# The first norm of a one-core inference step: tokens on partitions instead of channels

### Which function is being tuned?

```python
def rms_norm(x, w):
    xf = x.astype(jnp.float32)
    xf = xf * lax.rsqrt(jnp.mean(xf * xf, axis=-1, keepdims=True) + RMS_EPS)
    return xf.astype(x.dtype) * w

def gdn_mixer(x, s0, conv_buf, norm_w, w_in, conv_w, a_log, dt_bias, out_norm_w, w_out):
    proj = rms_norm(x, norm_w) @ w_in
    ...
    qkv, new_buf = causal_dwconv(qkv, conv_buf, conv_w)
```

### What does the change do?

Tokens stay on partitions for the norm. ScalarE and VectorE square `x_tok` with a sum along the row (ScalarE the sample tokens, block 1 and half of block 0; VectorE the other half), ScalarE takes the roots of all three columns of sums, VectorE the reciprocals, and the two engines scale the token rows by the inverse root into `x_unit`. TensorE turns the scaled rows block by block, and the norm weight is applied as ScalarE (high part) and VectorE (low part) read the turned block from PSUM. The raw tokens, which the residual needs, are turned as well: blocks 0 and 1 ahead of everything, the sample tokens behind unit 0. The convolution rows are loaded in four segments on partitions (4 x 28 and 4 x 19 rows), so that 8 and 11 wide transposes take the place of 32 and 44 narrow ones; they are placed between the lanes of unit 0 and behind it. Unit 0's split goes by halves, the low part of the second by GpSimd. The loads are put in another order, and the identity, block 1 and the norm rows are issued by ScalarE. The helper that would multiply columns of zeros on TensorE (`busy`) has a loop of zero passes. In the diff, cut to its core, most removed lines are left out; they stand in the kernel above.

```diff
+        x_unit = space.take(3, D)
...
+        GSEG, GBLK, GROW = 4, 8, NB * GP + GW
+        FSEG, FBLK, FROW = 4, 11, NB * FP + FW
+        g_rows = space.take(GBLK, P, parts=GSEG * GROW)
+        f_rows = space.take(FBLK, P, parts=FSEG * FROW)
...
+        TOKENS = ((0, P), (1, P), (2, TS))
+        RAW_BANK, NORM_BANK, G_BANK, F_BANK, LAST_RAW_BANK = (4, 5, 6, 7), 3, (1, 3), (4, 5), 6
+        F_CUT, E_COL = 6, 384
+        scaled_bank = lambda k: 1 + k % 3
...
         def pe_start(pe):
+            s, dve_steps, act_steps = S1["pe"], S1["dve"], S1["act"]
+
+            def busy(n):
+                for _ in range(0):
+                    pe.matmul(psum[:, 0, 0:T], idle_cols[:, 0:P], idle_cols, start=True, stop=True)
+            pe.wait_ge(dve_steps.sem, dve_steps.count("idle"))
+            busy(11)
             pe.wait_ge(ident_in, 16)
+            for n in (2, 3, 0, 1):
+                tb, h = n // 2, n % 2
+                if h == 0:
+                    pe.wait_ge(x_in[tb], 16)
+                for j in range(4):
+                    last = pe.transpose(psum[:, RAW_BANK[n], j * P:j * P + P], x_tok[:, tb, (4 * h + j) * P:(4 * h + j + 1) * P], ident)
+                last.then_inc(s.sem, s.step(f"raw{n}"))
             pe.wait_ge(norm_rows_in, 16 * 4)
+            for k in range(KD):
+                last = pe.transpose(psum[:, NORM_BANK, 5 * k:5 * k + 5], norm_rows[:, k * P:(k + 1) * P], ident[0:5, 0:5])
+            last.then_inc(s.sem, s.step("norm"))
+            busy(7)
+
+            def turn_scaled(k):
+                if k % 4 == 0:
+                    for eng in ("act", "dve"):
+                        pe.wait_ge(S1[eng].sem, S1[eng].count(f"half{k // 4}"))
+                for tb, rows in TOKENS:
+                    last = pe.transpose(psum[:, scaled_bank(k), tb * P:tb * P + rows], x_unit[0:rows, tb, k * P:(k + 1) * P], ident[0:rows, 0:rows])
+                last.then_inc(s.sem, s.step(f"scaled{k}"))
+
+            def products(k, l):
+                return three_products(pe, bank("gdn_in", 0, l)[:, 0:T], pair_tile(hi_ring[0], k, l), pair_tile(ring_lo[0], k, l),
+                                      hT_rounded[:, k, :], g_low_rounded(k), k == 0, k == KD - 1)
+            for k in range(3):
+                if k == 2:
+                    pe.wait_ge(dve_steps.sem, dve_steps.count("norm"))
+                turn_scaled(k)
+            busy(7)
+            for k in range(KD):
+                pe.wait_ge(x_lo, SPLITS["gdn_in"][0] + k + 1)
+                if k + 3 < KD:
+                    turn_scaled(k + 3)
+                if k == 0:
+                    pe.wait_ge(lo_done, 1)
+                    pe.wait_ge(lane_free[0], free_count("gdn_in", 0, 0, 0))
+                if k == 4:
+                    pe.wait_ge(w0_last_low, 1)
+                last = products(k, 0)
+            last.then_inc(half_done, 1)
+            pe.wait_ge(g_rows_in, 16 * 2 * GSEG)
+            for h in range(2):
+                for j in range(4):
+                    c = 4 * h + j
+                    last = pe.transpose(psum[:, G_BANK[h], j * GSEG * GROW:(j + 1) * GSEG * GROW], g_rows[:, c, :], ident[0:GSEG * GROW, 0:GSEG * GROW])
+                last.then_inc(s.sem, s.step(f"g{h}"))
+            pe.wait_ge(lane_free[1], free_count("gdn_in", 0, 0, 1))
+            for k in range(KD):
+                last = products(k, 1)
+            last.then_inc(unit_done, 1)
+            pe.wait_ge(rows_in, 16 * 11)
+            pe.wait_ge(act_steps.sem, act_steps.count("g0"))
+            pe.wait_ge(dve_steps.sem, dve_steps.count("g1"))
+            for h in range(2):
+                pe.wait_ge(act_steps.sem, act_steps.count(f"raw{h}"))
+                a, b = ((0, F_CUT), (F_CUT, FBLK))[h]
+                for c in range(a, b):
+                    last = pe.transpose(psum[:, F_BANK[h], (c - a) * FSEG * FROW:(c - a + 1) * FSEG * FROW], f_rows[:, c, :], ident[0:FSEG * FROW, 0:FSEG * FROW])
+                last.then_inc(s.sem, s.step(f"f{h}"))
+            pe.transpose(psum[:, F_BANK[1], E_COL:E_COL + 32], e_rows, ident[0:32, 0:32]).then_inc(s.sem, s.step("embed"))
+            pe.wait_ge(dve_steps.sem, dve_steps.count("raw2"))
+            for k in range(KD):
+                last = pe.transpose(psum[:, LAST_RAW_BANK, k * TS:(k + 1) * TS], x_tok[0:TS, 2, k * P:(k + 1) * P], ident[0:TS, 0:TS])
+            last.then_inc(s.sem, s.step("raw_last"))
 
         def act_start(act):
+            s, dve_steps, pe_steps = S1["act"], S1["dve"], S1["pe"]
+            act.dma_start(tables[:, 0:2 * P], ins["tables"][:, 0:2 * P]).then_inc(ident_in, 16)
+            act.dma_start(x_tok[:, 1, :], ins["x_prompt"].rearrange("b (t p) d -> p (b t) d", p=P)[:, 1, :]).then_inc(x_in[1], 16)
+            act.dma_start(norm_rows[0:1, :], ins["gdn_norm"]).then_inc(norm_rows_in, 16)
+            act.dma_start(norm_rows[1:2, :], ins["nsa_norm"]).then_inc(norm_rows_in, 16)
+            act.dma_start(norm_rows[2:4, :], ins["ffn_norm"]).then_inc(norm_rows_in, 16)
+            act.dma_start(norm_rows[4:5, :], ins["final_norm"].rearrange("(o d) -> o d", o=1)).then_inc(norm_rows_in, 16)
+            act.wait_ge(dve_steps.sem, dve_steps.count("ready"))
+            act.activation(table_use, eps_col, ACT.Sqrt, bias=eps_col)
+            act.wait_ge(x_in[2], 16)
+            act.activation(x_unit[0:TS, 2, :], x_tok[0:TS, 2, :], ACT.Square, accum_out=sums[0:TS, 2:3]).then_inc(s.sem, s.step("square2"))
+            act.wait_ge(x_in[1], 16)
+            act.activation(x_unit[:, 1, :], x_tok[:, 1, :], ACT.Square, accum_out=sums[:, 1:2]).then_inc(s.sem, s.step("square1"))
+            act.wait_ge(x_in[0], 16)
+            act.activation(x_unit[:, 0, x_cols(1)], x_tok[:, 0, x_cols(1)], ACT.Square, accum_out=part_sums[:, 1:2]).then_inc(s.sem, s.step("square0"))
+            act.wait_ge(dve_steps.sem, dve_steps.count("sum0"))
+            act.wait_ge(s.sem, s.count("square1"))
+            act.activation(inv_tok, sums, ACT.Sqrt, bias=eps_col, scale=1.0 / D).then_inc(s.sem, s.step("root"))
+            act.wait_ge(dve_steps.sem, dve_steps.count("inverse"))
+            for h in range(2):
+                act.activation(x_unit[:, 0, x_cols(h)], x_tok[:, 0, x_cols(h)], ACT.Copy, scale=inv_tok[:, 0:1]).then_inc(s.sem, s.step(f"half{h}"))
+            act.wait_ge(w0_first_in, 16)
+            act.copy(hi_ring[0][:, 0:HALF], slot(0)[:, 0:HALF]).then_inc(w0_first_high, 1)
+            act.sem_inc(w_in[0], 16)
+            act.wait_ge(dve_steps.sem, dve_steps.count("norm"))
             for k in range(KD):
+                act.wait_ge(pe_steps.sem, pe_steps.count(f"scaled{k}"))
+                act.activation(hT_rounded[:, k, :], psum[:, scaled_bank(k), 0:T], ACT.Copy, scale=norm_w[:, k, 0:1]).then_inc(x_hi, 1)
+                if k == 1:
+                    act.wait_ge(w_in[0], landed_count("gdn_in", 0, 0))
+                    act.copy(hi_ring[0][:, HALF:2 * HALF], slot(0)[:, HALF:2 * HALF]).then_inc(hi_done, 1)
             high_part(act, "gdn_in", 0, 1, KD * 2, free=True)
+            act.wait_ge(pe_steps.sem, pe_steps.count("g0"))
+            dst, src = turned_g(0)
+            act.copy(dst, src).then_inc(s.sem, s.step("g0"))
+            for n in range(2):
+                dst, src = raw_turned(n)
+                act.copy(dst, src).then_inc(s.sem, s.step(f"raw{n}"))
 
         def dve_start(dve):
+            s, act_steps, pe_steps = S1["dve"], S1["act"], S1["pe"]
+            dve.memset(idle_cols, 0.0).then_inc(s.sem, s.step("idle"))
+            dve.memset(sums, 1.0)
+            dve.memset(eps_col, EPS).then_inc(s.sem, s.step("ready"))
             dve.memset(pick_cols[:, 0:VH - 1], 0.0)
             dve.memset(pick_cols[:, VH:], 0.0)
             dve.memset(pick_cols[:, VH - 1:VH], 1.0)
             dve.memset(xpg[0][:, 0:GP], 0.0).then_inc(lane_free[0], 2)
             dve.memset(xpg[1][:, 0:GP], 0.0).then_inc(lane_free[1], 2)
+            dve.wait_ge(s.sem, s.count("ready"))
+            dve.wait_ge(x_in[0], 16)
+            dve.tensor_tensor_reduce(x_unit[:, 0, x_cols(0)], x_tok[:, 0, x_cols(0)], x_tok[:, 0, x_cols(0)], 1.0, 0.0, ALU.mult, ALU.add,
+                                     part_sums[:, 0:1]).then_inc(s.sem, s.step("square0"))
+            dve.wait_ge(s.sem, s.count("square0"))
+            dve.wait_ge(act_steps.sem, act_steps.count("square0"))
+            dve.tensor_tensor(sums[:, 0:1], part_sums[:, 0:1], part_sums[:, 1:2], ALU.add).then_inc(s.sem, s.step("sum0"))
             dve.wait_ge(act_steps.sem, act_steps.count("root"))
+            dve.reciprocal(inv_tok, inv_tok).then_inc(s.sem, s.step("inverse"))
+            dve.wait_ge(s.sem, s.count("inverse"))
+            for h in range(2):
+                if h:
+                    dve.wait_ge(pe_steps.sem, pe_steps.count("norm"))
+                    dve.tensor_copy(norm_w, psum[:, NORM_BANK, 0:5 * KD].rearrange("p (a b) -> p a b", a=KD)).then_inc(s.sem, s.step("norm"))
```

(118 more changed lines are left out.)

50 lines of the change are left out of this document (13 added, 37 removed).

### Where does the old version spend its time?

The page is one execution under the profiler, slowest core; times in us unless marked ns, Lnnn a source line. Parts: engine busy times, 40 slices in busy tenths (PEclk is TensorE's granted clock), DMA queues, the critical chain, the costliest instruction groups (busy, mean ns, idle before and its releaser), DMA issues. The chain is left out here.

```text
span 1531.1 us, 37333 instructions
## 1 busy us (share of the span) xinstructions
PE 1448.1 (95%) x13662; PEld 1266.2 (83%) x13662; DVE 926.6 (61%) x1803; ACT 796.2 (52%) x1604; POOL 331.3 (22%) x518
## 2 busy tenths in 40 slices
PE   6999998999989999889999999998999979999998
PEld 5999886677657767569999999997667769999997
DVE  5889545554554455574677763444777776777731
ACT  4766734665556566543444442324666654444531
POOL 0344044333364423320000000103333100000000
PEclk7999999999999999979999999999999999999999
DMA  8665353435644442355555666846666535555651
GB/s 175 228 196 174 122 111 65 104 73 92 116 91 108 72 101 63 86 133 147 140 155 145 159 159 128 241 138 198 197 191 203 174 108 159 139 142 158 171 140 35
DMA packets 287842, 211.98 MB, mean 138 GB/s; under 512 B 29711, under 2 KB 279599, under 8 KB 287296
## 3 DMA queue, kind: packets, MB, share of 16 engines
q1 hardware_dynamic: 278822, 179.73, 45.2%
q0 software_dynamic: 8880, 30.48, 7.1%
q10 hardware_dynamic: 42, 0.44, 0.1%
HBM read 187.76 MB, written 22.85 MB: 138 GB/s over the span
## 5 line engine op out<-in xcount | busy, mean ns | idle before, releaser
L621 PE MATMUL psum<-h_rounded,weights_low 128*128 128x320 f32 x1248 | 393.1, 315 | 2.7 <-DVE weights_low L597 2.7
L623 PE MATMUL psum<-h_rounded,weights_high 128*128 128x320 f32 x1248 | 387.7, 311 | 0.0
L622 PE MATMUL psum<-weighted_x_low,weights_high 128*128 128x320 f32 x864 | 267.4, 309 | 0.0
L621 PEld LDWEIGHTS psum<-h_rounded,weights_low 128*128 128x128 f32 x1248 | 235.7, 189 | 8.7 <-DVE weights_low L597 3.4
L623 PEld LDWEIGHTS psum<-h_rounded,weights_high 128*128 128x128 f32 x1248 | 235.5, 189 | 0.0
L597 DVE TENSOR_TENSOR weights_low<-sbuf_resident,weights_high 128x2048 fp32r<-128x2048 f32 x89 | 203.2, 2286 | 31.0 <-ACT weights_high L582 30.8
L582 ACT CAST weights_high<-sbuf_resident 128x2048 fp32r<-128x2048 f32 x90 | 170.0, 1892 | 93.8 <-PE psum L623 60.6
L1290 ACT COPY sbuf_resident<-psum 64x256 f32<-64x256 f32 x256 | 108.4, 424 | 137.1 <-PE psum L1227 134.7
L622 PEld LDWEIGHTS psum<-weighted_x_low,weights_high 128*128 128x128 f32 x864 | 166.1, 192 | 0.2
L689 POOL COPY sbuf_stages<-sbuf_stages 128x2 f32<-128x2 f32 (+1 forms) x76 | 34.5, 453 | 454.0 <-DVE sbuf_stages L2019 384.0
L699 DVE SCALAR_TENSOR_TENSOR sbuf_stages<-sbuf_stages,sbuf_resident 128x344 f32<-128x344 f32 (+1 forms) x184 | 105.5, 573 | 44.9 <-ACT sbuf_stages L681 41.1
(11 more groups left out here) (470 smaller groups left out, 2966.9 us busy)
## 6 DMA issues: line engine op xcount, KB each, us to landing
sbuf_resident<-in_ffn_w_up_dram SPq DMA_DIRECT2D x88, 512.0 KB, 5.0
sbuf_resident<-in_gdn_w_in_dram SPq DMA_DIRECT2D x48, 512.0 KB, 5.0
sbuf_resident<-in_ffn_w_down_dram SPq DMA_DIRECT2D x32, 704.0 KB, 5.8
sbuf_resident<-in_cache_nsa_kv_dram SPq DMA_DIRECT2D x256, 64.0 KB
sbuf_stages<-in_state_gdn_s_dram POOLq DMA_DIRECT2D x16, 512.0 KB, 8.9
out_gdn_s_sample_dram<-sbuf_stages SPq DMA_DIRECT2D x16, 512.0 KB, 4.1
sbuf_resident<-in_gdn_w_out_dram SPq DMA_DIRECT2D x16, 512.0 KB, 5.2
sbuf_stages<-in_cache_nsa_kv_dram POOLq DMA_DIRECT2D x64, 128.0 KB, 2.9
```

What stands on the lines that cost most here:

```text
L621: pe.matmul(out, w_lo, x_hi_tile, start=first, stop=False)
L622: pe.matmul(out, w_hi, x_lo_tile, start=False, stop=False)
L623: return pe.matmul(out, w_hi, x_hi_tile, start=False, stop=last)
```

### How long did it take before?

| what | value |
|---|---|
| time, median of 3 runs | 1534.1 us (1528.93 to 1536.89) |
| the profiled execution: time, span | 1533.0 us, 1531.1 us |
| TensorE busy | 1448.1 us (95%) |
| TensorE weight loads | 1266.2 us (83%) |
| VectorE busy | 926.6 us (61%) |
| ScalarE busy | 796.2 us (52%) |
| GpSimd busy | 331.3 us (22%) |
| mean granted TensorE clock | 0.975 |

### What did the forecast say?

The bound was the order in which TensorE gets work before the first projection. From 7 us, 23 us of work and 2 of waits end at 32, a gain of 7, weighed to 5: 1529.0 us, range 1522.0 to 1537.0.

### Did it help?

Change in run time: -0.79%.

The changed kernel takes 1520.6 us against 1534.02 us (medians of 20 runs each): 0.9921 of the time before, interval 0.9906 to 0.9937, or about 12.1 us less (9.7 to 14.4). The profiled execution took 1520.06 us, with a span of 1518.1 us against 1531.1 us.

A forecast was written before the change was run, and what follows sets the result against it.

The forecast's parts named there:

- What is saved ahead of unit 1 passes to the end: Start of the first projection: TensorE runs without a gap behind the first product, so time saved ahead should reach the end.
- The gain needs the full clock, else it is nil: TensorE's start: the gain of 7 us needs the full clock; if the grant falls, some 7 us come back.
- 0.29 us for a wide turn: Price of one wide transpose on TensorE at the start, taken as 4.70/16 from the kernel before.
- the loss of 7 us for the low rate: TensorE's start: some 7 us come back if the granted clock falls in a gap ahead of the scaled turns.
- Products from 16 us, unit 0 and all turns done at 32 us, a gain of 7: First projection: products start near 16 us between scaled turns; TensorE's work from 7 us ends at 32, gaining 7 us.
- the sum: TensorE's start: raw turns 4.7, norm rows 0.6, scaled 5.9, products 6.8, convolution and sample turns 5, together 23 us.
- The rival: Start: grant falls by 13 us, turns and products don't raise it, GpSimd's half unit is late: 1538 us; no chance given.

### Why was the prediction wrong?

The prediction said 1529 us, 1522 to 1537, a gain of 5 us; measured were 1520.6 us, a gain of 12.1 us (9.7 to 14.4). The main cause of the gain is the start of the first projection: the first product moves from 29.80 to 14.49 us, unit 1 (the second 1 MB of weights) starts at 31.40 us, and the GDN core behind the projection is entered 7.72 us earlier. About 4.4 us more (2.0 to 6.7; 12.1 less 7.7) come in the core, which the change doesn't touch.

With TensorE held back at the start by a wait for GpSimd, the core was entered 8.03 us later again and the time grew by 7.4 us, to 1527.4 us. Six kernels together say it more firmly. Three enter the core within 0.4 us of the kernel before (the one just named, one with all turns ahead of the products, one with thirty one-column products of zeros on TensorE first); they took 0.9969, 0.9993 and 1.0011 of the time before. Three enter it 7.3 to 8.1 us earlier (the changed kernel, and it with five wide or five one-column products of zeros first); they took 0.9921, 0.9962 and 0.9936. On average (0.9991 and 0.9940), 7.9 us of earlier entry gave 7.9 us of time. But within either group the kernels differ by more than 6 us, and the changed kernel is the fastest of its three.

- **What is saved ahead of unit 1 passes to the end.** Right for the start. As the whole sum it failed, and this cost most, 4.4 of the 7.1 us that were missed: it put what the stages behind could add at nothing. The kernel held back, entered as late as before, kept an advantage of 4.8 us (2.1 to 7.4), so the later part isn't a consequence of the earlier start. Another kernel held back as long, by thirty one-column products of zeros in TensorE's program, had none of it (1534.5 us).
- **The gain needs the full clock, else it is nil.** This failed too: it took the likeliest figure from 7 to 5 us. The changed kernel's start ran at the low rate, products 0.267 us apart until about 25 us, and gained 7.72 us. With five wide products of zeros ahead, the turns ran faster (2.15 against 3.65 us) and unit 1 started 1.33 us earlier, which is what the high rate in the first turns was worth. The core was entered 0.37 us later even so, behind a longer wait for ScalarE (2.67 against 0.98 us). What the high rate would be worth in the products as well, no run shows.
- **0.29 us for a wide turn.** Mis-sized: the row of 4.70 us holds 32 turns of one record each, 16 wide, 8 of 64 rows and 8 of 5, and was divided by 16. In that row the wide turns follow each other 0.213 us apart from 8.3 to 11.0 us, as in the changed kernel, which is the low rate; with zeros ahead they come to 0.109 us. So the price that was meant for the full clock lay above that of the low rate, and the loss of 7 us for the low rate was set on top. The clock column, 1.00 between 12 and 13 us, was read rightly there: turns of 5 rows stand 0.062 us apart, against 0.107 us in the changed kernel at the low rate. But it is 1.00 from 8 to 11 us as well, where the wide turns ran at the low rate.
- **Products from 16 us, unit 0 and all turns done at 32 us, a gain of 7.** 14.49 us, 31.40 us and 7.72 us: the total came out, by luck. From the first turn to unit 1 the changed kernel took 25.1 us, where the sum had 23 and 2 of waits. From start to start the raw turns took 3.6 us, not 4.7, and the wide turns of the convolution rows with the embedding and the sample tokens 2.7, not 5; but the norm rows took 0.9, not 0.6, the scaled turns 7.1, not 5.9, and the products 10.8, not 6.8, as half of them ran at the low rate. TensorE waited for nothing.
- **The rival: 1538 us, with the grant falling by 13 us, turns and products not raising it, and GpSimd late.** The low rate was there and stayed to about 25 us, but GpSimd's half, needed by the fifth tile, was done at 16.32 us, when the second tile's products began, and no wait came of it.

Neither the new norm nor the new order gained alone. With the new norm and the wide turns, but all turns and row loads ahead of the products, the time was 0.9993 of before (0.9974 to 1.0013), as TensorE stood 4.7 us for rows that it needed only later. With the old norm and its narrow turns put behind the products it was 1.0026 (1.0 to 1.0052), as the turns had filled a wait of 6.5 us for the old norm. The norm makes the products ready; the order lets TensorE get to them. The wide turns and the order of the loads were not changed by themselves.

What stays open is the later part. The traces show its pieces. Between the two profiled executions the core gains 7.1 us: 2.9 us in the wait for cache rows (3.99 against 1.06 us), 1.0 us by a gap of "issue" that only the kernel before has, and, as an estimate from how the two traces drift apart behind the first gap and behind the wait, some 2 us by stretches at a granted clock of 0.50 (from 240 to 242 us and from 452 to 454 us, for example) where the changed kernel's is 1.00. The other six kernels have a gap of "issue" of 1.1 to 2.8 us in the core, too, and its place goes with the number of TensorE's instructions; their wait for cache rows is 2.6 to 4.4 us in five and none in one; and the granted clock fell to 0.50 after some of these and not after others. How much of the 4.4 us is due to which, and why the cache rows came at 85 or at 121 GB/s, no run isolates; the profiles are single draws, and the one of the kernel held back was 7 us above that kernel's median. That the place of the instructions sets the later part is argued from the two kernels held back and from the gap's places, not shown. The Trainium skill, "Runtime: NRT & Kernel Launch", section "Instruction fetch mechanics", says that an engine's program is fetched by DMA in blocks of 16 KiB, 256 instructions, and that a branch out of the blocks held stalls for a fetch. The profile agrees as far as it goes: one of two queues named "instruction" moved 1.03 MB in 63 packets, 16 KB each; which block a gap waited for, no trace here shows.

### What carries over to other kernels?

Work that an in-order engine does "while it waits anyway" is free only as long as the wait lasts: shorten the wait and move that work behind in the same change, or neither pays. Read what a merged row contains before dividing it by a count, and read an engine's rate from the spacing of its instructions. A gain of under one per cent in a program with loops behind the change should be tested with the start put back: the stages behind may move by as much for reasons that aren't the change's.

### What did the runs show of the hardware?

- The granted-clock column is 1.00 from the first microsecond of the changed kernel on, while products of 320 columns start 0.267 us apart until about 25 us, against 0.146 us from 60 to 80 us. The Trainium skill, "TensorE: Matmul & The Clock Gate", Part 1: The HAM clock gate, names 1.2 GHz as the state in which the array begins, and says of the clock's trace events that they have been seen to be unreliable. As an estimate from that figure, 320 columns at one column a cycle take 0.267 us, so the spacing agrees, and the column doesn't.
- Turns of 128x128 32-bit values follow each other 0.213 us apart at the low rate (the changed kernel, 6.6 to 9.5 us) and 0.109 us at the high one (with zeros ahead, 7.5 to 8.8 us). Turns of 28 or 19 rows took 0.107 us each in the kernel before at a granted clock of 0.50, half as much as one wide turn.
- A product of a single column on 128x128 32-bit weights is no small thing: 30 took 12.96 us, 0.43 us each (two MATMUL records), twice a wide turn at the low rate.
- Two kernels that reach the GDN core within 0.3 us of each other, with the same work in it, took 1527.4 and 1534.5 us (0.9969 and 1.0011 of the time before, with intervals that don't meet).
